# SSM mixing with products three steps behind and two sum banks, and the last unit of two projections taken tile by tile

### Which function is being tuned?

```python
def ssd_branch(...):                      # per direction d, chunk of 128 tokens, head h
    y[i] += sum_j exp(cum[i] - cum[j]) * (C[i] . B[j]) * dt[j] * x[j]    # inside the chunk, j on one side of i
    y[i] += exp(cum[i]) * C[i] . state    # from the chunks before, state carried on
    return gated_group_rms(y, z, norm_w)  # z: a slice of h @ w_in

def mixer_sublayer(...):
    ...
    y = merged @ w_out
    return xc + mods_c[2] * rms_norm(y_c, n_post), x + mods_x[2] * rms_norm(y_x, n_post)

def swiglu(h, w1, w3, w2):
    return (jax.nn.silu(h @ w1) * (h @ w3)) @ w2     # then the same norm and residual
```

### Which lines change?

The products of a half are made three steps behind its differences, not two, and their sums alternate between banks 5 and 1. For this the differences use one bank per direction (0 and 2) in place of two, so each waits until the one before is read; the third bank left over (3) goes to the gate pieces. In layer 1 some gate pieces move ahead into the projection stage (`Z_TAIL`). In the output projections and the down projection, the last weight unit goes tile by tile, and each tile's copy and norm start when it is done.

```diff
-            def __init__(self, l, name, tiles, func, weights):
+            def __init__(self, l, name, tiles, func, weights, banks=(6, 7)):
...
-                return ps[6 + piece % 2][:, 0:256]
+                return ps[self.banks[piece % len(self.banks)]][:, 0:256]
...
+        def project_last(pe, g, banks, tiles, src, tile_done):
+
+            pe.wait_ge(lo_ready, 2 * (g + 2))
+            w = [view(whi, g + 1), view(wlo, g + 1)]
+            for j, tile in enumerate(tiles):
+                for k in range(4):
+                    a = [h[:, 4 + k, tile * P:(tile + 1) * P] for h in src]
+                    last = three(pe, ps[banks[j]][:, :], a, [w[0][:, k, :], w[1][:, k, :]], False, k == 3)
+                last.then_inc(unit_used if j == len(tiles) - 1 else tile_done, 1)
...
-        Z_TAIL, Z_HEAD = [0, 0], [6, 6]
+        Z_TAIL, Z_HEAD = [0, 1.7], [6, 6]
...
-            return 2 * SG * len(tiles) + 2 + 2 * SG * NT
+            return 2 * SG * len(tiles) + 3 + 2 * SG * NT
...
-                        dve.tensor_tensor(s, s, ps[m % 2][:, :].rearrange("p (h i) -> p h i", h=4), ALU.min).then_inc(seg_out, 1)
+                        dve.tensor_tensor(s, s, ps[0][:, :].rearrange("p (h i) -> p h i", h=4), ALU.min).then_inc(seg_out, 1)
...
-                        dve.tensor_tensor(yo, yo, ps[5][:, :], ALU.add).then_inc(intra_out, 1)
+                        dve.tensor_tensor(yo, yo, ps[5 - 4 * (n % 2)][:, :], ALU.add).then_inc(intra_out, 1)
...
-                        if m % 2 and m >= 3:
-                            add_intra(m // 2 - 1)
+                        if m % 2 and m >= 5:
+                            add_intra(m // 2 - 2)
...
-                    for m in range(halves + 2):
+                    for m in range(halves + 3):
...
-                            if m >= 2:
-                                pe.wait_ge(seg_out, m - 1)
+                            if m:
+                                pe.wait_ge(seg_out, m)
...
-                                last = pe.matmul(ps[2 * d + m % 2][:, :], cum_lhs[q:q + 32, tok],
+                                last = pe.matmul(ps[2 * d][:, :], cum_lhs[q:q + 32, tok],
...
-                        if m >= 2:
-                            n, half = divmod(m - 2, 2)
+                        if m >= 3:
+                            n, half = divmod(m - 3, 2)
...
-                            pe.wait_ge(mixed, m - 1)
-                            if half == 0 and n:
-                                pe.wait_ge(intra_out, n)
+                            pe.wait_ge(mixed, m - 2)
+                            if half == 0 and n >= 2:
+                                pe.wait_ge(intra_out, n - 1)
...
-                                last = pe.matmul(ps[5][:, h * HD:(h + 1) * HD],
-                                                 seg[:, (m - 2) % 4, h % 4, :], xtok[:, tile, c:c + HD], start=True, stop=True)
+                                last = pe.matmul(ps[5 - 4 * (n % 2)][:, h * HD:(h + 1) * HD],
+                                                 seg[:, (m - 3) % 4, h % 4, :], xtok[:, tile, c:c + HD], start=True, stop=True)
...
                 @block.vector
                 def _(dve):
-                    dve.wait_ge(unit_used, b0)
-                    for b in range(2):
-                        for tile in ALL_TILES:
-                            dve.tensor_copy(yb[:, tile, b * 512:(b + 1) * 512], ps[2 * tile + b][:, :]).then_inc(y_out, 1)
-                    post_norm_dve(dve, yb, rows, ALL_TILES, squared, means, roots, rows_out, 4, scaled)
+                    dve.wait_ge(rows_out, 4)
+                    for j in range(NT + 2):
+                        if j < NT:
+                            if j < NT - 1:
+                                dve.wait_ge(tile_done, j + 1)
+                            else:
+                                dve.wait_ge(unit_used, b0)
+                            for b in range(2):
+                                dve.tensor_copy(yb[:, j, b * 512:(b + 1) * 512], ps[2 * j + b][:, :]).then_inc(y_out, 1)
+                        if 1 <= j <= NT:
+                            post_mean(dve, j - 1, squared, 2 * j, means)
+                        if j >= 2:
+                            post_scale(dve, yb, rows, j - 2, roots, j - 1, scaled)
...
-            z = Filler(l, "zf", tiles, ACT.Copy, [Z_TAIL[l]] * 6 + [Z_HEAD[l]] + [1] * ssm_slots(tiles))
+            z = Filler(l, "zf", tiles, ACT.Copy, [Z_TAIL[l]] * 6 + [Z_HEAD[l]] + [1] * ssm_slots(tiles), (6, 7, 3))
```

More of the change, by code:

```diff
@@ L330, in program @@
         class Filler:
-            def __init__(self, l, name, tiles, func, weights):
-                self.l, self.tiles, self.n, self.func = l, tiles, len(tiles), func
+            def __init__(self, l, name, tiles, func, weights, banks=(6, 7)):
+                self.l, self.tiles, self.n, self.func, self.banks = l, tiles, len(tiles), func, banks
                 self.a0, self.b0 = span[f"{name}{l}"]
@@ L395, in pe @@
                             pe.wait_ge(lo_ready, 2 * (g + 1))
-                        if piece >= 2:
-                            pe.wait_ge(self.out, piece - 1)
+                        if piece >= len(self.banks):
+                            pe.wait_ge(self.out, piece - len(self.banks) + 1)
                     wh, wl = view(whi, g), view(wlo, g)
@@ L927, in _ @@
                                 act.wait_ge(intra, m - 3)
-                            act.activation(seg[:, m % 4, :, :], ps[2 + m % 2][:, :].rearrange("p (h i) -> p h i", h=4),
+                            act.activation(seg[:, m % 4, :, :], ps[2][:, :].rearrange("p (h i) -> p h i", h=4),
                                            ACT.Copy).then_inc(backward, 1)
@@ L1016, in _ @@
                             spread_rows(tiles[m // 4 + 2])
-                    add_intra(len(jobs) - 1)
+                    for n in range(max(len(jobs) - 2, 0), len(jobs)):
+                        add_intra(n)
                     n_up = n_in = 0
@@ L1030, in _ @@
                             pt = part[:, n_in % 2, :]
-                            dve_step(dve, dve.tensor_tensor(by_head(pt), by_head(ps[2 + n_in % 2][:, :]),
+                            dve_step(dve, dve.tensor_tensor(by_head(pt), by_head(ps[2 + 3 * (n_in % 2)][:, :]),
                                                             wide(hg(ecum, d, tile, g)), ALU.mult))
@@ L1107, in _ @@
                     for i, (s, d, g) in enumerate(steps):
-                        modulation(halves + 2 + i)
-                        fill.pe(pe, 9 + halves + i)
+                        modulation(halves + 3 + i)
+                        fill.pe(pe, 10 + halves + i)
                         tile = ORDER[d][s]
@@ L1114, in _ @@
                                 pe.wait_ge(inter_out, n_in - 1)
-                            pe.matmul(ps[2 + n_in % 2][:, :], cT[:, g, tile * P:(tile + 1) * P], state[:, d, g, :],
+                            pe.matmul(ps[2 + 3 * (n_in % 2)][:, :], cT[:, g, tile * P:(tile + 1) * P], state[:, d, g, :],
                                       start=True, stop=True).then_inc(inter, 1)
@@ L1893, in program, with post_norm_act @@
         post_sq, x_sq = small[:, 0:8], small[:, 8:12]
-        def post_norm_act(act, yb, tiles, junk, y_out, squared, means, roots, x_out=None, x_squared=None, early=None):
+        def post_norm_act(act, yb, tiles, junk, y_out, squared, means, roots, x_out=None, x_squared=None, early=None, by_tile=False):
             n = len(tiles)
-            for b in {None: (0, 1), True: (0,), False: (1,)}[early]:
+            for j in range(n + 1 if by_tile else 0):
+                for b in range(2 if j < n else 0):
+                    tile, m = tiles[j], 2 * j + b
+                    act.wait_ge(y_out, m + 1)
+                    if m >= 2:
+                        act.wait_ge(squared, m - 1)
+                    act.activation(junk[:, b, :], yb[:, tile, b * 512:(b + 1) * 512], ACT.Square,
+                                   accum_out=post_sq[:, 2 * tile + b:2 * tile + b + 1]).then_inc(squared, 1)
+                if j:
+                    s = 2 * tiles[j - 1]
+                    act.wait_ge(means, j)
+                    act.activation(post_sq[:, s:s + 1], post_sq[:, s:s + 1], ACT.Sqrt).then_inc(roots, 1)
+            for b in () if by_tile else {None: (0, 1), True: (0,), False: (1,)}[early]:
                 for j in range(n + 1):
@@ L1924, in post_norm_pool, with post_mean, post_scale @@
                 pool.tensor_tensor(xres[:, tile, :], xres[:, tile, :], yb[:, tile, :], ALU.add).then_inc(x_out, 1)
+        def post_mean(dve, tile, squared, count, means):
+            s = 2 * tile
+            dve.wait_ge(squared, count)
+            dve_step(dve, dve.tensor_scalar(post_sq[:, s:s + 1], post_sq[:, s:s + 1], post_sq[:, s + 1:s + 2], 1.0 / D,
+                                            ALU.add, ALU.mult))
+            dve.tensor_scalar(post_sq[:, s:s + 1], post_sq[:, s:s + 1], EPS, None, ALU.add).then_inc(means, 1)
```

(61 more changed lines are left out.)

### What did one profiled run look like?

The page is one execution under the profiler, slowest core; times in us unless marked ns, Lnnn a source line. Parts: engine busy times, 40 slices in busy tenths (PEclk is TensorE's granted clock), DMA queues, the critical chain, the costliest instruction groups (busy, mean ns, idle before and its releaser), DMA issues. The chain is left out here.

```text
span 2998.4 us, 35070 instructions
## 1 busy us (share of the span) xinstructions
PE 2660.5 (89%) x13303; PEld 2161.0 (72%) x13303; DVE 1461.8 (49%) x1697; ACT 1325.3 (44%) x1693; POOL 785.3 (26%) x356
## 2 busy tenths in 40 slices
PE   4978999999898699997777898888599999999997
PEld 2765678977777588876554677656488888888886
DVE  2265512431432323202355324342478888888887
ACT  2452422232342333312441423334367777777765
POOL 0321233233213344433331543634200000000000
PEclk9988999999999799999888999989799999999999
DMA  6256232122212233322246332422389999999997
GB/s 202 85 166 195 77 97 85 57 78 84 60 41 70 76 98 97 97 79 65 64 121 195 120 98 78 141 71 99 113 283 346 369 352 334 344 370 351 338 340 290
DMA packets 234601, 496.52 MB, mean 166 GB/s; under 512 B 14896, under 2 KB 111440, under 8 KB 234320
## 3 DMA queue, kind: packets, MB, share of 16 engines
q1 hardware_dynamic: 234232, 494.39, 48.6%
q10 hardware_dynamic: 216, 0.07, 0.0%
HBM read 493.37 MB, written 1.05 MB: 165 GB/s over the span
## 5 line engine op out<-in xcount | busy, mean ns | idle before, releaser
L291 POOL TENSOR_TENSOR unit_lo<-raw_units,unit_hi 128x1024 fp32r<-128x1024 f32 x248 | 595.5, 2423 | 1180.0 <-ACT unit_hi L283 1180.0
L2357 DVE TENSOR_TENSOR moe_unit_lo<-moe_raw,moe_unit_hi 128x2048 fp32r<-128x2048 f32 (+1 forms) x283 | 611.8, 2174 | 107.1 <-ACT moe_unit_hi L2351 105.6
L2351 ACT ACTIVATE moe_unit_hi<-moe_raw 128x2048 fp32r<-128x2048 f32 (+1 forms) x283 | 514.6, 1822 | 230.3 <-PE bank L312 222.2
L283 ACT ACTIVATE unit_hi<-raw_units 128x1024 fp32r<-128x1024 f32 (+1 forms) x250 | 247.5, 1039 | 557.0 <-PE bank L312 453.6
L310 PE MATMUL bank<-unit_hi,hT_hi 128*128 128x256 f32 (+1 forms) x1168 | 424.6, 364 | 35.2 <-PEq L1228 13.3
L311 PE MATMUL bank<-unit_lo,hT_hi 128*128 128x256 f32 (+1 forms) x1168 | 402.6, 345 | 0.0
L312 PE MATMUL bank<-unit_hi,hT_lo 128*128 128x256 f32 (+1 forms) x1168 | 402.0, 344 | 0.0
L310 PE MATMUL bank<-moe_unit_hi,xe_T_hi 128*128 128x512 f32 (+1 forms) x768 | 290.7, 378 | 1.1 <-DVE xe_T_lo L2388 1.1
L310 PEld LDWEIGHTS bank<-unit_hi,hT_hi 128*128 128x128 f32 x1168 | 228.7, 196 | 85.2 <-issue 49.2
L311 PE MATMUL bank<-moe_unit_lo,xe_T_hi 128*128 128x512 f32 (+1 forms) x768 | 287.2, 374 | 0.0
L312 PE MATMUL bank<-moe_unit_hi,xe_T_lo 128*128 128x512 f32 (+1 forms) x768 | 286.4, 373 | 0.0
(11 more groups left out here) (385 smaller groups left out, 4240.4 us busy)
## 6 DMA issues: line engine op xcount, KB each, us to landing
moe_raw<-in_moe_w SPq DMA_DIRECT2D x224, 1024.0 KB, 7.3
raw_units<-in_w_in SPq DMA_DIRECT2D x160, 512.0 KB, 3.7
moe_raw<-in_moe_w SPq DMA_DIRECT2D x64, 768.0 KB, 4.4
ada_unit<-in_ada_w SPq DMA_DIRECT2D x40, 1024.0 KB, 5.3
raw_units<-in_ffn_w SPq DMA_DIRECT2D x66, 512.0 KB, 3.7
raw_units<-in_w_branch SPq DMA_DIRECT2D x48, 512.0 KB, 3.5
ada_first<-in_ada_w SPq DMA_DIRECT2D x8, 1024.0 KB, 12.2
raw_units<-in_w_out SPq DMA_DIRECT2D x16, 512.0 KB, 3.5
```

The lines of the kernel that those rows point to most:

```text
L283: act.activation(half_of(view(whi, g), half), half_of(view(raw, g), half), ACT.Copy).then_inc(hi_ready, 1)
L291: eng.tensor_tensor(lo, whole, hi.bitcast(F32), ALU.subtract).then_inc(lo_ready, 1)
L2351: act.activation(moe_hi[:, at_unit % RING, 0:n], moe_raw[:, at_unit % SLOTS, 0:n], ACT.Copy).then_inc(hi_m, 1)
L2357: dve.tensor_tensor(moe_lo[:, at_unit % SLOTS, 0:n], moe_raw[:, at_unit % SLOTS, 0:n], moe_hi[:, at_unit % RING, 0:n].bitcast(F32), ALU.su ...
```

### How fast was the old version?

| | before |
|---|---|
| median of 3 executions | 2999.84 us |
| the profiled execution | 2999.68 us, span 2998.4 us |
| PE busy | 2660.5 us (89%) |
| DVE, ACT, POOL busy | 1461.8, 1325.3, 785.3 us |
| mean granted TensorE clock | 0.943 of full |
| SSM mixing, layer 0 | its first difference starts at 174.0 us |
| SSM mixing, layer 1 | its first difference starts at 1550.9 us |
| output projection, layer 0 | last matmul starts near 998.6, last residual add ends at 1017.4 us |
| down projection | last matmul starts at 1407.8, last residual add ends at 1428.7 us |
| output projection, layer 1 | last matmul starts at 2115.8, last residual add ends at 2127.3 us |

### What happened to the run time?

New time over old: 0.9961, so close to no change.

The kernel after the change takes 2990.14 us (median of 8; 2984.73 to 2992.97) against 3000.18 us before (median of 8; 2997.05 to 3006.97), a ratio of 0.9961 with a 95% interval of 0.995 to 0.9973. That is faster, by 10 to 12 us, where 29 us were forecast.

The account below looks back on a forecast made before the run. The prediction took TensorE to set the pace in SSM mixing and the last matmul to hold up the tails. Savings of 15 + 14.5, about 29 us, gave 2971 us, range 2960 to 2984.

Parts of the forecast that it names:

- Of the 29 us forecast: Whole kernel: 15 us saved in SSM mixing plus 14.5 us in the projection tails, all reaching the end.
- TensorE sets the pace of SSM mixing: SSM mixing: TensorE is busy 14.4 of 17 us; its 21.9 us of waits ahead of the products go nearly all.
- 14 of the 22 us are kept: SSM mixing: of about 22 us of waits removed, some return through difference bank, adaLN buffers and clock; 14 us stay saved.
- the forecast's worst case: SSM mixing: TensorE waits 2.5 us for the single difference bank in each of 24 steps, 60 us; held unlikely.
- The 1 us forecast from moving them: Layer 1: gate pieces moved to where TensorE waits for turned tiles give perhaps 1 us more.
- The tails give 7, 5.5 and 2 us.: Last units by tile save 7 us in down projection, 5.5 in layer 0's output projection, 2 in layer 1's.
- Scale and add take turns at 3.5 us per tile.: Down projection's tail: a scale takes 3.08 us while GpSimd adds, 1.28 alone, so a tile costs 3.5 us.
- The strongest way to the other side: SSM mixing: single difference bank costs 60 us against 37 gained, about 3023 us; held unlikely, chance of any slower result 0.03.

### Why the gain was 10 us and not 29

**Main cause.** The waits ahead of the SSM products did go away, as forecast, but the time went straight into waits for adaLN weights. In layer 0's mixing 12.8 us of waiting ahead of the products went, TensorE's idle time for adaLN weights rose from 2.5 us to 18.9 us, and the stage after it began at 327.9 us, against 327.6 before. Of the 29 us forecast, 15 were to come from SSM mixing, and they did not come; the other 14.5 were to come from the tails, and 11.4 did. The weights were late because SyncE works off one list in order: an adaLN load stood behind a gate weight load that waited until GpSimd had made the low parts of the unit before it. With those gate weight loads two slots later in the list, and nothing else changed, the changed kernel took 2967.96 us in place of about 2990; the same edit in the kernel before gave 2995.39 against 3002.79 us, 7 us less, and in the changed kernel 17 us by the ratios (0.9961 to 0.9903) and 22 by the medians. In layer 0 the edit brought the stage after the mixing forward from 327.9 to 309.3 us in the changed kernel, and from 327.6 to 326.3 in the kernel before. By the Trainium skill (DMA: Bandwidth & Descriptors, Anatomy of one DMA — SWDGE (gpsimd) path), "any semaphore wait happens on the issuing sequencer before dispatch". The traces agree: from 190 to 200 us the DMA engines were busy for 0.41 of the time, with TensorE waiting for weights that had not been asked for until 196.64 us.

**TensorE sets the pace of SSM mixing, and its wait ahead of the products, 22 us in both layers, goes.** Right: the wait for the add that frees the sum bank fell from 21.9 us to nothing. This was read from idle time, though, and idle time taken away at one wait is a gain only if no other wait stands right behind it.

**14 of the 22 us are kept, after deductions for the difference bank, the adaLN buffers and the clock.** This is the step that failed. The deductions named the right resource, the adaLN weights, but gave it only a part of 8 us and worked out no time at which its loads come; in layer 0 alone the waits for these weights grew by 16.4 us. With the tails alone the kernel had the ratio of the whole change, 0.9961, so about 0 of the 14 us were kept, within some 6 us. The question should have been when each load could be issued if TensorE ran ahead, and the order of SyncE's list answers it. The single difference bank cost little: 2.0 us in 3 waits in layer 0 and 3.4 us in 3 waits in layer 1, where the forecast's worst case had 60.

**Layer 1.** Little of its share of the 14 us was to be had. As the kernels stood, the stretch from norm to gate fell from 227.0 to 225.1 us: the waits for adaLN weights rose there from 6.3 to 10.5 us. With the gate weight loads late in both kernels it took 220.7 us with the change against 220.6. In that pair the wait of 9.1 us ahead of its products fell to 2.7, but TensorE waited longer in the scan for VectorE's weighted `x` (9.9 us against 6.4), at the start for the skip coefficients (6.2 against 4.5), and 3.4 us for the difference bank. The gate pieces that moved into the projection filled some of the wait for turned tiles, as forecast (3.7 us against 6.6), but the stretch ahead of the mixing took 2.7 us longer with them (107.8 us from the norm to the last copy of the decay rows, against 105.1). The 1 us forecast from moving them was not seen, and no run isolates it.

**The tails give 7, 5.5 and 2 us.** The mechanism was right, and the tails are the whole measured gain: with them alone the kernel took 2991.67 us against 3002.79, a ratio of 0.9961, the ratio of the whole change. The sizes, from the start of the last matmul to the end of the last residual add: the down projection went from 20.9 to 13.6 us, 7.3 saved, as counted. Layer 0's output projection went from 18.5 to 15.0 us, 3.5 saved and not 5.5. What was missing is a dependency that the count left out: the residual itself is loaded again there, issued at 995.2 and 995.8 us, and the adds began only when it had landed at 1004.35 us, though the first scaled tile was ready at 999.4. With the reload moved ahead of the stage's weight loads, 1.9 us came back, which makes the saving 5.4. Layer 1's output projection saved 0.6 us (11.4 to 10.8) and not 2. The three sum to 11.4 us. With two tiles, VectorE takes the first tile's mean after the last tile's copy, so ScalarE loads the table for the root (1.28 us) after the last matmul there, as before.

**Scale and add take turns at 3.5 us per tile.** Right. After the change a scale still takes 3.09 us while GpSimd adds, and 1.28 us alone. By the Trainium skill (SBUF — State Buffer, SBUF: two separate sides) VectorE and GpSimd share a pair of ports, and where a VectorE operation has two inputs in SBUF and GpSimd reads SBUF too, whichever starts first holds the pair to its end. The traces agree: the scale that starts at 1409.35 us, beside an add that ends at 1411.35, ends at 1412.44, and the next add starts only then, at 1412.52, 1.17 us after the one before ended. Where the adds were held back by the reload, the four scales took 1.28 us each.

**The strongest way to the other side**, 60 us of waits for the single difference bank, did not happen. The forecast failed in another way, with the gain taken back by another wait, and that had no chance of its own in it.

Not settled: from the last SiLU of layer 1's gate to the last residual add of its output projection the changed kernel took 466.8 us and the kernel before 465.3, though the change should have saved 0.6 there. That goes with the granted clock and not with the change. The changed kernel with its reload moved took 466.7 us and the kernel before with late gate weight loads 468.0, and these three had a granted clock of 0.50 to 0.58 in one stretch of 10 us shortly ahead of that projection's last matmuls. The kernel before, the one with the tails alone and the changed one with late gate weight loads took 464.5 to 465.3 us, with 0.83 or more at that place. Why the clock fell in some and not in others stays open.

### What carries over to other kernels?

Before a wait is booked as a gain, ask what TensorE meets next if it arrives that much earlier, and follow that input back to its issue: a load can be late although the DMA engines have time to spare (0.41 busy here), because it stands behind another in an in-order list that waits on a semaphore. When two streams share one list, put the load whose wait can block behind the loads of the stream that is needed sooner; a delay of two slots cost nothing here and made the change worth 22 to 27 us in place of 10 to 12. When a tail is cut by tile, list every input of its last operation, the reloaded residual among them.

### What was not expected?

Moving the gate weight loads by two slots in a list of DMA issues gave 7 us to the kernel before and 17 to 22 us to the kernel after. Most of the 7 us came from layer 1, where the kernel before had a wait of 6.0 us for adaLN weights. Two traces that stood 5.8 us apart in layer 0's mixing met again at the same adaLN product, at 253.88 and 253.78 us. A common start time after different histories can be a sign that something outside the changed engines sets it, but it is no proof: the trace with the tails alone, whose mixing is that of the kernel before, reaches this product at 257.34 us. Around every hole the granted clock fell as well (0.60 from 200 to 210 us, where TensorE had stood still for 8.5 us, 0.54 from 250 to 260, and 0.65 from 1580 to 1590 in layer 1), so the first products after a wait were slow too: the adaLN group of 16 took 1.94 us there, and 1.07 us at full clock.
